# Attention: the second half of a generation group is issued behind the first scores of its loop, and its two copies one addition or exponential later

## The chip, the cores and the metric

The kernel runs on the eight cores of one Trainium2 chip. Each core computes 2,048 of the 16,384 output positions (a quarter of one of the two sequences) and there is no traffic between cores. The metric is the device time in microseconds (us) of the slowest core, and the median over runs is what is compared.

The engines are TensorE (PE in the rows, its weight loads PEld), VectorE (DVE), ScalarE (ACT), GpSimd (POOL) and SyncE (SP), which issues DMAs here.

## The reference

One layer of a hybrid encoder. Two token mixers read the same normalised input: a gated MLP that mixes positions in chunks of 128, and a latent attention with 8 heads over all 8,192 positions of the sequence. Their outputs are gated, merged and projected, and a gated MLP with a short convolution follows. What matters here is the attention:

```
kv = (rms_norm(c_kv, kv_norm_g) @ w_ukv).reshape(B, S, N_HEADS, QK_NOPE + V_DIM)
k_nope, v = kv[..., :QK_NOPE], kv[..., QK_NOPE:]
...
s = jnp.einsum('bqhd,bkhd->bhqk', q_blk, k).astype(jnp.float32) * scale
p = jax.nn.softmax(s, axis=-1).astype(v.dtype)
return jnp.einsum('bhqk,bkhd->bqhd', p, v)
```

Keys and values of a head are not stored for all heads: they are made ("generated") from the normalised latent `kvnT` (256 x 8,192) while the attention runs.

## The kernel before

The program has five parts, one after the other: keys (latent and rotary key, up to 430 us of the profile), queries, attention (475 to 1840 us), the gated mixer and merge, and the last MLP. The change is in the attention.

**Steps.** The attention runs 1,024 steps n. A head h has 128 steps: two blocks of 64, one for each half of the core's 2,048 queries, and in a block each step kt takes 128 keys against 1,024 queries. For step n:

- S(n), `scores(n)`: six matmuls on TensorE, lines 689 to 694, into two PSUM banks. Each is on half of the array's rows, so they run in pairs.
- E(n): one exponential on ScalarE (line 959, 128x1024) into one of six buffers of P. In an even step that is six or more back it waits for the addition that frees its buffer.
- A(n), n even, `add_pair(n)`: VectorE adds the P of steps n and n+1 to a float32 sum, 128x2048 (line 1222). It needs E(n) and E(n+1). At the start of a block it is a copy (line 1425).
- V1 and V2, `values_1` and `values_2`: the products with the values, lines 709/710 and 718/719, into banks 4 and 5.

**Groups.** Keys and values of a head come in 16 groups g of 512 positions. A group has a first half, `make_1` (lines 727, 733, array rows split low and high), and a second half, `make_2` (lines 746, 749), which adds the other part of the 256-long sum with the roles of the two halves of the array swapped. Then two copies take it out of PSUM: K, `k_out`, on ScalarE (the keys, 128x512, line 959) and C, `v_out`, on VectorE (the values, line 1416). I name them by their step: C(546) is the copy of the group whose loop is n = 546. After K, SyncE swaps halves of the keys with two DMAs for use eight or more steps later.

Groups 4 to 15 of head 0 come every four steps from n = 4. For each later head they come every 6 and 8 steps in turn, from step 72 of the head before (g0, eight steps into its second block) to step 176 counted the same way (g15). So g8 has its loop at the very first step of the new head and g9 at the step of the block's sums:

```
return 4 * (g - 3) if h == 0 else 128 * (h - 1) + 72 + 7 * g // 2 * 2
```

**PSUM.** Banks 4 and 5 hold the outputs. The other six are a ring of three slots of two banks, shared by scores, groups and the sums of a block (`TURN`, `USER`, `ring`). Before a user writes a slot, `slot_free` waits for the reader of the user three back. In a loop n with a group the users are: group, S(n+3), S(n+4), and then S(n+5), which gets the slot of the group and waits for both K and C. S(n+3) waits for E(n+1), S(n+4) for E(n+2).

**Order on the engines.** It is written out by hand, a loop of n = 0, 2, 4, ... on each engine, and each engine works strictly in its order. TensorE: first half of the group, sums of the block before, S(n+3), V1 of n-2 and n-1, second half, S(n+4), V2 of n-2 and n-1. ScalarE: E(n), K two exponentials after the loop's step, and at a block's end a copy of bank 4 (`take_a`) and the logarithm and exponential for 1/sum (`inverse`). VectorE: C, then at a block's start the fold of the old sum (`fold`, line 1222, 128x1024) and a copy of bank 5 (`take_b`, line 1440), then A(n), then once per block the scaling (`normalise`). V1 of the first step of a block waits for `take_a` and `take_b`. The block's sums (lines 754, 755) are made in the loop at step 70 of the count (step 6 of the next block).

I call the end of a head's first block odd (n = 64, 192, ...) and that of its second even (n = 128, 256, ...). The first group of a head, g0, has its loop eight steps after an odd end; g8 has its own at an even one.

Of the kernel before, what the change touches and what calls it, by code (L numbers as in the profile page):

```python
# [91 lines left out]
def build():  # L92
# [236 lines left out]
    GEN_AT = {gen_step(h, g): (h, g) for h in range(H) for g in range(16) if h > 0 or g > 3}  # L329
# [150 lines left out]
    def pe_prog(e):  # L480
# [255 lines left out]
        def make_2(h, g):  # L736
            gs = slice(g * 512, (g + 1) * 512)
            bk, bv = ring("g", 16 * h + g)
            e.wait_ge(k_h1, 16 * h + g + 1)
            e.wait_ge(w_h1, 16 * h + g + 1)  # L740
            inst = None
            for c in range(2):
                for j in (0, 1) if c == 0 else (2, 3):
                    kk = slice(g * 512 + j * 128, g * 512 + (j + 1) * 128)
                    for cc in range(2):
                        inst = e.matmul(PB[bv][:, j * 128:(j + 1) * 128], lhsT=kvnT[LO, cc, kk], rhs=wkv[LO, cc, 1024 + h * 128:1152 + h * 128], start=False, stop=(cc == 1), skip_group_check=True)
                if c == 1:
                    inst.then_inc(w_mm, 1)
                inst = e.matmul(PB[bk], lhsT=wkv[HI, c, h * 128:(h + 1) * 128], rhs=kvnT[HI, c, gs], start=False, stop=(c == 1), skip_group_check=True)  # L749
            inst.then_inc(k_mm, 1)  # L750
# [12 lines left out]
        for n in range(0, N_ALL, 2):  # L763
            if n in GEN_AT:
                make_1(*GEN_AT[n])
            if n in SUM_AT:
                slot_free("b", SUM_AT[n])
                sums(SUM_AT[n], *ring("b", SUM_AT[n]))
            if n + 3 < N_ALL:
                scores(n + 3)  # L770
            if n > 0:
                values_1(n - 2)
                values_1(n - 1)
            if n in GEN_AT:
                make_2(*GEN_AT[n])
            if n + 4 < N_ALL:
                scores(n + 4)
            if n > 0:
                values_2(n - 2)
                values_2(n - 1)  # L780
# [176 lines left out]
    def act_prog(e):  # L957
# [139 lines left out]
        def k_out(h, g):  # L1097
            i = 16 * h + g
            e.wait_ge(k_mm, i + 1)
            act(KT[:, g * 512:(g + 1) * 512], PB[ring("g", i)[0]], AF.Identity).then_inc(k_ev, 1)  # L1100
# [17 lines left out]
        for n in range(N_ALL):  # L1118
            b, kt = divmod(n, 64)
            h = b // 2  # L1120
            ba, bb = ring("s", n)
            e.wait_ge(p_sa, n + 1)
            e.wait_ge(p_s, n + 1)
            if n >= NP:
                e.wait_ge(p_pv, n - NP + 1)
                e.wait_ge(p_v2a, n - NP + 1)
                e.wait_ge(p_acc, (n - NP) // 2 + 1)
            act(Pb[n % NP], psum[:, ba * 512:(ba + 2) * 512], AF.Exp, scale=rstdk[:, kt * 8 + h:kt * 8 + h + 1]).then_inc(p_exp, 1)
            if n - 2 in GEN_AT:
                k_out(*GEN_AT[n - 2])  # L1130
            if b > 0 and kt == 2:
                take_a(b - 1)
            if n - 3 in SUM_AT:
                inverse(SUM_AT[n - 3], ring("b", SUM_AT[n - 3])[0])
# [75 lines left out]
    def dve_prog(e):  # L1210
# [239 lines left out]
            v_out(0, g)  # L1450
        for n in range(0, N_ALL, 2):
            b, kt = divmod(n, 64)
            if n in GEN_AT:
                v_out(*GEN_AT[n])
            if kt == 0 and b > 0:
                fold(b - 1)
                take_b(b - 1)
            add_pair(n)
            if n - 6 in SUM_AT:
                normalise(SUM_AT[n - 6])  # L1460
        fold(2 * H - 1)
# [446 lines left out]
```

## Time and profile before

| | |
|---|---|
| median of 3 runs | 2862.2 us (2857.48 to 2975.96) |
| the profiled execution's own time | 2863.1 us |
| span of its slowest core, core 2 | 2861.6 us (cores 2841.6 to 2861.6) |
| granted TensorE clock, mean of core 2 | 0.964 |
| busy share of the span: PE, DVE, ACT, POOL | 88%, 71%, 58%, 17% |
| attention, 500 to 1800 us: same | 94 to 96%, 90 to 95%, 83 to 87%, near 0 |
| instructions | 58,710 |

All rows are of core 2. Matmuls are pipelined: a row gives each a length of 0.38 us while they are issued 0.215 us apart in pairs, so a busy TensorE still has room. "Idle before" is the time an engine sat idle in front of an instruction, and behind the arrow stands what ended it. A granted clock of 1.00 is 2.4 GHz, 0.50 is 1.2 GHz.

### The profile page before, as it was taken

The numbers are of one execution on the slowest core, as the hardware profiler recorded it, in microseconds if no ns is written. First come the engines' busy times: TensorE is split into PE (matmuls) and PEld (weight loads), VectorE is DVE, ScalarE is ACT, GpSimd is POOL, SyncE is SP. The second block draws the span as 40 slices with busy tenths as digits, with TensorE's granted clock in tenths as the row PEclk, the third lists the DMA queues.
The fourth block names the chain that finished last, engine by engine and source line by source line (L and its number), as shares of the span: only waits on it lengthen the run. The fifth ranks groups of instructions, "written<-read, shape, count | busy, mean of one in ns | idle before, by whom it ended". The sixth has DMA issues, their size and how long they took to land.

```text
span 2861.6 us, 58710 instructions; the slowest of 8 cores (2841.6 to 2861.6 us)
## 1 busy us (share of the span) xinstructions
PE 2525.0 (88%) x19562; PEld 1249.5 (44%) x19562; DVE 2023.9 (71%) x1789; ACT 1650.3 (58%) x1815; POOL 484.5 (17%) x431
## 2 busy tenths in 40 slices
PE   3876777999999999999999999798599989989989
PEld 1332235555454554545455454344244434444434
DVE  3766685999999999999999999745111157734871
ACT  2753573888888888888888888632011124412430
POOL 3632170000000000000000000024222223421440
PEclk9998897999999999999999999899799999999999
DMA  8853102000000000000000003110733234574645
GB/s 137 128 131 126 41 1 52 18 16 16 11 16 11 17 15 13 17 11 15 13 17 17 11 15 68 29 50 1 103 30 30 44 82 55 72 113 86 74 65 120
DMA packets 152138, 134.75 MB, mean 47 GB/s; under 512 B 42672, under 2 KB 131888, under 8 KB 151600
## 3 DMA queue, kind: packets, MB, share of 16 engines
q0 software_dynamic: 100480, 66.89, 18.3%
q1 hardware_dynamic: 51376, 64.11, 7.8%
q8 instruction: 176, 2.88, 0.4%
q14 instruction: 106, 0.87, 0.1%
HBM read 159.57 MB, written 13.11 MB: 60 GB/s over the span
## 4 chain that ended last, share of the span: by engine, by line
PE 44%; DVE 36%; issue 10%; DMA 5%; ACT 4%; POOL 1%; DVEq 1%; SPq 0%; ACTq 0%; POOLq 0%
DVE big L1222 27%; PE psum L319 25%; DVE big L1213 5%; PE psum L949 5%; ACT big L959 4%; DMA big<-wup 2%; PE psum L689 2%; PE psum L709 2%; PE psum L693 2%; PE psum L691 2%; PE psum L718 2%; DVE big L1306 1%; DMA big<-wC 1%; DVE big L1416 1%; DMA big<-posp 1%
## 5 line engine op out<-in xcount | busy, mean ns | idle before, releaser
L959 ACT ACTIVATE big<-psum,big 128x1024 bf16<-128x1024 f32 (+3 forms) x1143 | 1197.5, 1113 | 353.6 <-PE psum L319 281.9
L319 PE MATMUL psum<-big 128*128 128x512 bf16 (+3 forms) x5510 | 1049.1, 346 | 222.8 <-ACT big L959 47.9
L1222 DVE TENSOR_TENSOR big<-big 128x2048 f32<-128x2048 bf16 (+4 forms) x558 | 1195.6, 2145 | 65.7 <-ACT big L959 13.3
L319 PEld LDWEIGHTS psum<-big 128*128 128x128 bf16 x5510 | 464.5, 99 | 795.1 <-issue 316.6
L959 ACT ACTIVATE big<-psum 128x1024 bf16<-128x1024 f32 (+7 forms) x461 | 318.3, 713 | 587.6 <-PE psum L319 428.0
L689 PE MATMUL psum<-big 64*128 64x512 bf16 x1024 | 386.4, 377 | 38.9 <-DVE big L1416 25.6
L1222 DVE TENSOR_TENSOR big<-psum,big 128x512 f32<-128x512 f32 (+2 forms) x170 | 96.2, 600 | 416.0 <-ACT big L959 228.3
L690 PE MATMUL psum<-big 64*128 64x512 bf16 x1024 | 389.6, 380 | 0.0
L692 PE MATMUL psum<-big 64*128 64x512 bf16 x1024 | 386.4, 377 | 0.0
L694 PE MATMUL psum<-big 64*128 64x512 bf16 x1024 | 386.3, 377 | 0.0
L693 PE MATMUL psum<-big 64*128 64x512 bf16 x1024 | 385.8, 377 | 0.0
L691 PE MATMUL psum<-big 64*128 64x512 bf16 x1024 | 385.7, 377 | 0.0
L1213 DVE SCALAR_TENSOR_TENSOR big<-psum,big 128x1023 f32<-128x1023 f32 (+5 forms) x435 | 355.4, 842 | 34.9 <-ACT big L959 11.8
L1639 POOL TENSOR_TENSOR big<-big 128x512 bf16<-128x512 f32 (+7 forms) x227 | 257.5, 1151 | 545.3 <-DVE big L1222 246.6
L709 PE MATMUL psum<-big 64*128 64x512 bf16 x1024 | 304.9, 378 | 25.9 <-DVE big L1440 25.3
L718 PE MATMUL psum<-big 64*128 64x512 bf16 x1024 | 305.2, 378 | 0.7 <-PE psum L710 0.7
L710 PE MATMUL psum<-big 64*128 64x512 bf16 x1024 | 305.3, 378 | 0.0
L719 PE MATMUL psum<-big 64*128 64x512 bf16 x1024 | 305.3, 378 | 0.0
L1645 POOL DMA_DIRECT2D big<-wC x8 | 4.2, 562 | 1309.0 <-PE psum L749 1309.0
L959 ACT ACTIVATE big<-big 128x512 f32<-128x512 f32 (+6 forms) x182 | 146.0, 819 | 92.9 <-DVE big L1222 53.6
L689 PEld LDWEIGHTS psum<-big 64*128 64x128 bf16 x1024 | 96.1, 94 | 201.6 <-issue 147.6
L709 PEld LDWEIGHTS psum<-big 64*128 64x128 bf16 x1024 | 95.8, 94 | 133.5 <-issue 37.1
(97 smaller groups left out, 2262.2 us busy)
## 6 DMA issues: line engine op xcount, KB each, us to landing
big<-wup POOLq DMA_DIRECT2D x44, 512.0 KB, 6.3
big<-big SPq DMA_DIRECT2D x320, 64.0 KB, 2.0
big<-xkv POOLq DMA_DIRECT2D x12, 1024.0 KB, 18.7
big<-wdn POOLq DMA_DIRECT2D x16, 704.0 KB, 8.8
big<-xkv SPq DMA_DIRECT2D x4, 2048.0 KB, 9.5
big<-xq SPq DMA_DIRECT2D x4, 2048.0 KB, 17.9
out<-big SPq DMA_DIRECT2D x16, 512.0 KB, 8.0
xn_keep<-big SPq DMA_DIRECT2D x4, 1024.0 KB, 10.1
```

The lines of the kernel that those rows point to most:

```text
L319: inst = e.matmul(out, lhsT=l, rhs=rh, start=(i == 0), stop=(i == len(pairs) - 1))
L689: e.matmul(sa, lhsT=RT[LO, ks], rhs=QR[LO, h, qx], start=True, stop=False, skip_group_check=True)
L690: e.matmul(sb, lhsT=RT[HI, ks], rhs=QR[HI, h, qx], start=True, stop=False, skip_group_check=True)
L691: e.matmul(sa, lhsT=KT[LO, ks], rhs=QN[LO, h, qa], start=False, stop=False, skip_group_check=True)
L692: e.matmul(sb, lhsT=KT[HI, ks], rhs=QN[HI, h, qc], start=False, stop=False, skip_group_check=True)
L693: e.matmul(sa, lhsT=KX[LO, ks], rhs=QX[LO, h, qx], start=False, stop=True, skip_group_check=True).then_inc(p_sa, 1)
L694: e.matmul(sb, lhsT=KX[HI, ks], rhs=QX[HI, h, qx], start=False, stop=True, skip_group_check=True).then_inc(p_s, 1)
L709: e.matmul(PB[4], lhsT=VV[LO, ks], rhs=Pb[n % NP][LO, 0:512], start=first, stop=False, skip_group_check=True).then_inc(p_v1a, 1)
L718: e.matmul(PB[5], lhsT=VV[LO, ks], rhs=Pb[n % NP][LO, 512:1024], start=False, stop=end, skip_group_check=True).then_inc(p_v2a, 1)
L959: return e.activation(out=out, in_=in_, func=func, **kw)
L1213: return e.scalar_tensor_tensor(out=out, in0=in0, scalar=scalar, in1=in1, op0=op0, op1=op1)
L1222: return e.tensor_tensor(out=out, in0=in0, in1=in1, op=op)
```

## The change

The second half of a group moves up on TensorE, from behind the value products of the loop to directly behind S(n+3). K moves from behind E(n+2) to behind E(n+3). C moves from in front of everything in loop n to behind A(n).

```diff
@@ -768,11 +768,11 @@
             if n + 3 < N_ALL:
                 scores(n + 3)
+            if n in GEN_AT:
+                make_2(*GEN_AT[n])
             if n > 0:
                 values_1(n - 2)
                 values_1(n - 1)
-            if n in GEN_AT:
-                make_2(*GEN_AT[n])
             if n + 4 < N_ALL:
                 scores(n + 4)
@@ -1126,8 +1126,8 @@
             act(Pb[n % NP], psum[:, ba * 512:(ba + 2) * 512], AF.Exp, scale=rstdk[:, kt * 8 + h:kt * 8 + h + 1]).then_inc(p_exp, 1)
-            if n - 2 in GEN_AT:
-                k_out(*GEN_AT[n - 2])
+            if n - 3 in GEN_AT:
+                k_out(*GEN_AT[n - 3])
             if b > 0 and kt == 2:
                 take_a(b - 1)
@@ -1450,12 +1450,12 @@
         for n in range(0, N_ALL, 2):
             b, kt = divmod(n, 64)
-            if n in GEN_AT:
-                v_out(*GEN_AT[n])
             if kt == 0 and b > 0:
                 fold(b - 1)
                 take_b(b - 1)
             add_pair(n)
+            if n in GEN_AT:
+                v_out(*GEN_AT[n])
             if n - 6 in SUM_AT:
                 normalise(SUM_AT[n - 6])
```

How it moves VectorE's work is seen around an even block end, the first one (n = 128). `w_mm` is signalled by the second half of the group, `p_exp` by the exponentials, `p_v2a` by the value products. Before, from the copy of g7 (n = 120) to the scaling:

```order
L1416 CAST big<-psum 128x512 [waits w_mm]
L1222 TENSOR_TENSOR big<-big 128x2048 [waits p_exp,p_acc] x4
L1416 CAST big<-psum 128x512 [waits w_mm]
L1222 TENSOR_TENSOR big<-big 128x1024 [waits p_acc,p_sum]
L1440 COPY big<-psum 128x512 [waits p_v2a,p_o]
L1425 CAST big<-big 128x2048 [waits p_exp,p_fold]
L1222 TENSOR_TENSOR big<-big 128x2048 [waits p_exp,p_acc] x2
L1416 CAST big<-psum 128x512 [waits w_mm]
L1222 TENSOR_TENSOR big<-big 128x2048 [waits p_exp,p_acc] x4
L1222 TENSOR_TENSOR big<-big 128x1024 [waits p_inv,p_oca,p_oc]
```

and in the changed kernel, from the same copy:

```order
L1416 CAST big<-psum 128x512 [waits w_mm]
L1222 TENSOR_TENSOR big<-big 128x2048 [waits p_exp,p_acc] x3
L1222 TENSOR_TENSOR big<-big 128x1024 [waits p_acc,p_sum]
L1440 COPY big<-psum 128x512 [waits p_v2a,p_o]
L1425 CAST big<-big 128x2048 [waits p_exp,p_fold]
L1416 CAST big<-psum 128x512 [waits w_mm]
L1222 TENSOR_TENSOR big<-big 128x2048 [waits p_exp,p_acc] x3
L1416 CAST big<-psum 128x512 [waits w_mm]
L1222 TENSOR_TENSOR big<-big 128x2048 [waits p_exp,p_acc] x3
L1222 TENSOR_TENSOR big<-big 128x1024 [waits p_inv,p_oca,p_oc]
```

C of g8 stood in front of the fold and now stands behind it, the copy of bank 5 and the block's first copy of P. Every other C has moved behind one addition.

On TensorE, in the loop n = 8 (the same in every loop with a group): from S(n+3) to S(n+4), before,

```order
L689 MATMUL psum<-big 128x512 [waits p_exp]
L690 MATMUL psum<-big 128x512
L691 MATMUL psum<-big 128x512
L692 MATMUL psum<-big 128x512
L693 MATMUL psum<-big 128x512
L694 MATMUL psum<-big 128x512
L709 MATMUL psum<-big 128x512 [waits p_exp,p_v2a,p_pv]
L710 MATMUL psum<-big 128x512
L709 MATMUL psum<-big 128x512 [waits p_exp]
L710 MATMUL psum<-big 128x512
L746 MATMUL psum<-big 128x128 [waits k_h1,w_h1]
L746 MATMUL psum<-big 128x128 x3
```

and in the changed kernel:

```order
L693 MATMUL psum<-big 128x512
L694 MATMUL psum<-big 128x512
L746 MATMUL psum<-big 128x128 [waits k_h1,w_h1]
L746 MATMUL psum<-big 128x128 x3
L749 MATMUL psum<-big 128x512
L746 MATMUL psum<-big 128x128 x4
L749 MATMUL psum<-big 128x512
L709 MATMUL psum<-big 128x512 [waits p_exp,p_v2a,p_pv]
L710 MATMUL psum<-big 128x512
L709 MATMUL psum<-big 128x512 [waits p_exp]
L710 MATMUL psum<-big 128x512
```

The second half (L746, L749) has changed places with the two V1. S(n+4) and all behind it stand where they stood.

## Rows read from the trace of the kernel before

**Rows 1.** Waits in the attention, 475 to 1841 us: us in total, times, longest.

```profile
DVE big L1416 <- PE psum L746: 50.5, 27, 4.7
PE psum L689 <- DVE big L1416: 25.6, 56, 1.0
PE psum L709 <- DVE big L1440: 25.3, 15, 2.4
```

**Rows 2.** Chain of waits through C(546): start us, us, what.

```profile
1208.87 1.94 DVE big L1222
...
1211.08 0.14 DVE big L1416
...
1211.68 2.29 DVE big L1222
...
1214.06 2.30 DVE big L1222
```

**Rows 3.** Timeline of TensorE, first matmuls of S(525) and S(527): start us, us.

```profile
1179.09 0.38 PE L689 MATMUL psum<-big 64*128 64x512 bf16 x1
...
1181.24 0.38 PE L689 MATMUL psum<-big 64*128 64x512 bf16 x1
```

**Rows 4.** Timeline of VectorE around C(328), behind an odd block end.

```profile
913.23 4.69 DVE L1222 TENSOR_TENSOR big<-big 128x2048 f32<-128x2048 bf16 x2
920.97 0.69 DVE L1416 CAST big<-psum 128x512 bf16<-128x512 f32 x1 [3.05 <-PE psum L746]
921.58 8.21 DVE L1222 TENSOR_TENSOR big<-big 128x2048 f32<-128x2048 bf16 x4
```

**Rows 5.** Timeline of VectorE at an even block end, n = 512.

```profile
1163.63 0.68 DVE L1416 CAST big<-psum 128x512 bf16<-128x512 f32 x1
1164.23 1.22 DVE L1222 TENSOR_TENSOR big<-big 128x1024 f32<-128x1024 f32 x1
1165.37 0.68 DVE L1440 COPY big<-psum 128x512 f32<-128x512 f32 x1
```

**Rows 6.** TensorE there: S(515), last value product, S(517), V1(512), S(521).

```profile
1161.38 0.38 PE L689 MATMUL psum<-big 64*128 64x512 bf16 x1
...
1163.79 0.38 PE L719 MATMUL psum<-big 64*128 64x512 bf16 x1
1164.46 0.37 PE L689 MATMUL psum<-big 64*128 64x512 bf16 x1 [0.30 <-DVE big L1416]
...
1166.30 0.37 PE L709 MATMUL psum<-big 64*128 64x512 bf16 x1 [1.01 <-DVE big L1440]
...
1172.44 0.39 PE L689 MATMUL psum<-big 64*128 64x512 bf16 x1
```

**Rows 7.** Timeline of TensorE, first matmul of S(329).

```profile
915.44 0.39 PE L689 MATMUL psum<-big 64*128 64x512 bf16 x1
```

**Rows 8.** Timeline of ScalarE, E(329) and E(330).

```profile
916.57 1.11 ACT L959 ACTIVATE big<-psum,big 128x1024 bf16<-128x1024 f32 x1 [1.86 <-PE psum L694]
...
919.66 1.10 ACT L959 ACTIVATE big<-psum,big 128x1024 bf16<-128x1024 f32 x1
```

**Rows 9.** Chain of waits, E(523) to A(522).

```profile
1178.84 1.11 ACT big L959
...
1180.11 2.30 DVE big L1222
```

**Rows 10.** Timeline of ScalarE, E(521).

```profile
1174.76 1.11 ACT L959 ACTIVATE big<-psum,big 128x1024 bf16<-128x1024 f32 x1
```

**Rows 11.** Stretches: length, busy PE, PEld, DVE, ACT, POOL, PEclk, DMA share, GB/s.

```profile
567.30:570.70 3.40, 3.40 (x18) 1.50 (x20) 3.23 (x2) 0.99 (x2) 0.00 (x0) 0.50 0.00 0
...
1591.30:1594.70 3.40, 3.40 (x18) 1.49 (x20) 3.24 (x2) 0.97 (x2) 0.00 (x0) 0.50 0.00 0
```

**Rows 12.** Timeline of ScalarE, K(8) and K(12) of head 0.

```profile
489.62 0.60 ACT L959 ACTIVATE big<-psum 128x512 bf16<-128x512 f32 x1 [0.95 <-PE psum L749]
...
495.19 0.60 ACT L959 ACTIVATE big<-psum 128x512 bf16<-128x512 f32 x1 [0.95 <-PE psum L749]
```

## The prediction, made before the changed kernel was run

> **What bounds the kernel now.** I read the waits of the attention stretch first, since the change touches nothing else. There VectorE waits 50.5 us for TensorE in front of its copy C, 27 times, and TensorE waits 25.6 us for C in front of the scores and 25.3 us for the copy at a block's end in front of the values [rows 1]. The chain through one group then shows the common case: A(544) starts at 1208.87, C(546) at 1211.08, A(546) at 1211.68, A(548) at 1214.06 [rows 2]. VectorE never stops there: C is issued 2.21 after an addition, the addition 0.60 after C, the next 2.38 to 2.40 later. So VectorE sets the pace, and C adds only 0.41. TensorE has a little room: 2.15 from S(525) to S(527) [rows 3] against VectorE's 2.39, and about 0.44 for each half of a group. ScalarE takes 1.0 per exponential back to back, 0.5 more with K. Where VectorE does wait is after a block's end: before C(328) it sat idle 3.05 us [rows 4].
>
> **The change, part by part.** No work is added or removed, and no DMA moves on its own queue; SyncE's copies of K follow K a little later and are needed many steps after. What matters is who waits for C and K: S(n+5), which takes the group's PSUM slot, and everything behind it on TensorE.
>
> *The new loop (main cost).* After the change C follows A(n), and A(n+4) needs the exponential of S(n+5), which needs C. Step by step: 2.21 from A(n) to C [rows 2]; 0.69 for C [rows 4]; 0.15 from its end (C(512), 1163.63 + 0.68) to S(517) at 1164.46 [rows 5, 6]; 1.13 from S(329) at 915.44 to E(329) at 916.57 [rows 7, 8]; 1.11 for it; 0.16 from the end of E(523), 1178.84 + 1.11, to A(522) at 1180.11 [rows 9]. Sum 5.45. VectorE alone would need 2.21 + 0.60 + 2.39 = 5.20. Before, two additions lay between C and A(n+4), 4.8 us, so the same 3.24 from C's start were covered. Now the cover is 3.0 and the rest shows: I take 0.24 per group. It holds where VectorE sets the pace: g2 to g7 and g11 to g15 of each of seven heads, 77 groups, +18.5. Nothing slower stands in the loop: TensorE from S(n+5) to the next such S takes 3 x 2.15 + 0.9 = 7.4 in a period of 7.8, and K comes some 2 us ahead of C. Bounds: 0 where one of these latencies overlaps, 0.4 if a wait of several semaphores costs twice its 0.16; 0 to +31.
>
> *Odd block end, then the first group of a head (gain).* C(328) no longer stands in front of A(328). E(329) ends at 917.68, the addition before ends at 917.92 (913.23 + 4.69) [rows 4, 8], so A(328) starts at 918.0 and not 921.6. It gives most back at once: E(330) starts at 919.66 [rows 8], so E(331) at 920.66 at best, and A(330) at 921.9 against 921.58 + 2.38 = 924.0. K(328) now stands behind E(331), 921.66 to 922.26; S(333) 922.4, E(333) 923.5 to 924.65, A(332) 924.8 against 926.4. The next group pays its loop but is copied behind an addition and no longer behind the block's scaling, where it cost 0.59 and not 0.41. About 1.5 is left, seven times: -10.5.
>
> *Even block end (second cost).* Here three things meet: C(512) at 1163.63, the fold at 1164.23, the copy of PSUM at 1165.37 [rows 5]. TensorE's trail comes first. S(n+5) will start 3.05 after A(n); followed through four pairs (4 x 2.15, 0.44 for the first half, 0.90 for the first half and the second are 9.96 after A(504) for S(515)), against A(510) 7.84 after A(504). So S(515) stands 2.1 behind A(510), where A(510) was at 1163.63 - 2.21 = 1161.42 and S(515) at 1161.38 [rows 6], level with it. The last value product of the block starts 2.41 after S(515), 1163.79 [rows 6], and ends 0.38 later. Take A(510) as fixed at 1161.42: it ends at 1166.3, the copy can start at 1166.5 and not 1165.37, the block's first copy 0.6 later at 1167.1, C(512) 1.14 later (as fold to copy) at 1168.2, done 1168.9, S(517) at 1169.1 and not 1164.46. The values of the new block stood behind the PSUM copy and now stand behind S(517) too. They started at 1166.30 [rows 6]; at 1169.1 + 0.65 they are 3.4 late. S(521), 1172.44, is 3.4 late. Its exponential was 2.32 behind it, as K(518) blocked ScalarE (E(521) at 1174.76 [rows 10]); now 1.13: 1.2 back. K then stands in front of the logarithm that frees the next scores: 0.5 lost. The rest of that chain is as before, 3.1 from E(521) to E(522), as E(329) to E(330) [rows 8]. A(522) comes 3.4 - 1.2 + 0.5 = 2.7 late, seven times: +18.9, and 0.4 for the group behind. Bounds: 1.2 each if TensorE does not trail, 3.4 if ScalarE gives nothing back; 8 to 24.
>
> *Clock.* At odd block ends TensorE idled up to 2.4 us before the values [rows 1]. After five of the eight such ends the granted clock then read 0.50, the first at 567.3, the last at 1591.3 [rows 11]: 1.2 GHz for 3.4 us, half of it lost, 1.7 on the path. With TensorE trailing by 2.6, that wait shrinks to 0.5: -8.5. At even ends its wait grows to 2.9 (1166.2 to 1169.1), long enough to do the same: by the same five in eight, 7 x 5/8 x 1.7 = +7.4. Bounds: 0 to 11.9 for the second.
>
> *Head 0.* Groups come every 4 steps and ScalarE blocks at K: 489.62 to 495.19 is 5.57 per group [rows 12]. Now S, E (1.13), K (1.0 later, 0.6 long), 0.15, S(n+5) are 2.88, and TensorE needs 2.15 + 0.44 to the next S: 5.47. Eleven times 0.10: -1.1.
>
> **Sum.** 18.5 - 10.5 + 18.9 + 0.4 - 8.5 + 7.4 - 1.1 = +25.1 on the profiled execution's own 2863.1 us, which is 0.9 above the median of 2862.2. That gives 2888, 0.9% slower: less than the 2% that a measurement of this kernel can tell from no change.
>
> **Rivals.** *VectorE's waits simply go.* Its busy share is the one that sets the pace, and the 50.5 us in front of C [rows 1] all end on the second half that is moved up. If nothing takes their place: 2863.1 - 50.5 = 2813. The Trainium skill points this way (Perfetto Trace Analysis, Optimization Strategy): find the gaps of the most contended engine and have what they wait for start sooner. Against it: the gaps in rows 4 are closed by E(331) and S(333) within two additions. Chance 0.03.
>
> *Faster, as the copies stay hidden.* If S(n+5) to A(n+4) overlaps enough to come under 5.20, and the even ends do not lose because TensorE does not trail, only the odd ends, their clock and head 0 are left: -20.1, 2843. It decides at 0.25 us in the loop and at TensorE being level with A(510). The loop is made of latencies seen one at a time, which speaks for it; TensorE's order, which puts S(n+5) behind C, speaks against. Chance 0.11.
>
> *Loop hidden, even ends lost.* 2888 - 18.5 = 2870. Chance 0.16. *All of it worse*: clock down at all seven even ends and 0.4 per group, +4.5 and +12.3: 2905. Chance 0.10. The forecast as worked out: 0.60.
>
> **How the numbers follow.** The likeliest case gives 2888, with its own range of 2876 to 2900. The range of 2862 to 2906 takes in the case of 2870 and most of the worst one and leaves out the two faster cases (0.14) and some 0.03 above. Over 2% faster is below 2805, beyond the bare removal of all waits: 0.01. Over 2% slower is above 2919, beyond the worst case: 0.02. Within 2%: 0.97.
>
> **What would show it.** The wait of VectorE before L1416 for TensorE falls from 50.5 us to under 10, and additions wait for ScalarE instead, some 0.2 us each at about 77 places and more behind block ends. TensorE's wait for L1416 at L689 rises from 25.6 us to 50 or more, near 3 us at each even block end and under 1 elsewhere. Groups in mid-head take 7.8 and 10.2 us, not 7.6 and 10.0. The clock is at 0.50 no more after odd ends and is so after even ones. K no longer waits for L749. I am wrong if additions stay back to back through a group, or if the addition behind an even block end's sums comes no later than now.

## The result, and the profile after

| | before | changed |
|---|---|---|
| median of 4 runs, us | 2859.8 | 2901.0 (2895.8 to 2906.4) |
| ratio, 95% interval | | 1.0148 (1.0133 to 1.0163) |
| profiled execution's own time, us | 2863.1 | 2900.1 |
| its slowest core, core 2 in both, us | 2861.6 | 2898.5 |
| attention on core 2 (first scores to end of last addition), us | 1365.2 | 1405.5 |
| same, all cores | 1364.9 to 1367.5 | 1395.9 to 1411.0 |

One of the four executions of the kernel before fell into a slower state at a lower granted clock (2976.0 us; the other three have a median of 2857.5), as executions of other kernels did, and all ratios and the times below are those of the fast executions, where a kernel had any.

The change makes the kernel 1.5% slower: 2901 us where 2888 was forecast, inside the range. The attention grew by 40.3 us on core 2, where the terms of the sum came to 25.1. The parts around it took 3.4 us less in this execution than in the one before, without any edit there.

The head of the page of the changed kernel, core 2:

```profile
span 2898.5 us, 58710 instructions; the slowest of 8 cores (2863.0 to 2898.5 us)
## 1 busy us (share of the span) xinstructions
PE 2534.7 (87%) x19562; PEld 1254.5 (43%) x19562; DVE 2022.1 (70%) x1789; ACT 1680.5 (58%) x1815; POOL 486.7 (17%) x431
...
PE 58%; DVE 19%; issue 9%; ACT 8%; DMA 4%; POOL 1%; SPq 0%; DVEq 0%; ACTq 0%; POOLq 0%
```

The work is the same. The last line is the chain that ended last, over the whole kernel. Before, it read:

```profile
PE 44%; DVE 36%; issue 10%; DMA 5%; ACT 4%; POOL 1%; DVEq 1%; SPq 0%; ACTq 0%; POOLq 0%
```

VectorE held 36% of it and now holds 19%, TensorE went from 44% to 58%. So VectorE no longer sets the pace alone.

The pace itself is in the 16 copies that open a block (line 1425), first and last start. Before, then changed:

```profile
L1425 DVE CAST big<-big x16: 1214/1216/1227, 478.2 to 1762.2; 128x2048 f32<-128x2048 bf16 x16
```

```profile
L1425 DVE CAST big<-big x16: 1216/1218/1228, 480.3 to 1804.1; 128x2048 f32<-128x2048 bf16 x16
```

Fifteen blocks took 1284.0 us and now take 1323.8, 2.65 us more each.

The waits of the changed kernel in the attention, 475 to 1880 us (us in total, times, longest), which answer to [rows 1]:

```profile
DVE big L1222 <- ACT big L959: 91.3, 155, 2.3
PE psum L689 <- DVE big L1416: 75.5, 94, 2.7
DVE big L1416 <- PE psum L746: 12.9, 16, 1.4
DVE big L1440 <- PE psum L718: 9.9, 8, 1.4
PE psum L709 <- DVE big L1440: 5.7, 8, 1.0
ACT big L959 <- PE psum L749: 2.2, 2, 1.5
```

VectorE's wait in front of C fell from 50.5 us to 12.9, and in its place stand 91.3 us in which additions wait for ScalarE (7.5 before). TensorE's wait for C rose from 25.6 to 75.5, and its wait for the copy of bank 5 fell from 25.3 to 5.7.

**The loop in mid-head.** The group n = 532 of the changed kernel: VectorE, then the matmul L689 that opens S(537), then ScalarE:

```profile
1209.09 4.69 DVE L1222 TENSOR_TENSOR big<-big 128x2048 f32<-128x2048 bf16 x2 [0.35 <-ACT big L959]
1213.70 0.68 DVE L1416 CAST big<-psum 128x512 bf16<-128x512 f32 x1
1214.30 2.28 DVE L1222 TENSOR_TENSOR big<-big 128x2048 f32<-128x2048 bf16 x1
1216.94 4.69 DVE L1222 TENSOR_TENSOR big<-big 128x2048 f32<-128x2048 bf16 x2 [0.35 <-ACT big L959]
...
1214.53 0.37 PE L689 MATMUL psum<-big 64*128 64x512 bf16 x1 [0.31 <-DVE big L1416]
...
1215.65 3.34 ACT L959 ACTIVATE big<-psum,big 128x1024 bf16<-128x1024 f32 x3 [0.31 <-PE psum L694]
```

A(532) starts at 1211.49 (the second of the two in the first row), C(532) 2.21 later, S(537) 0.83 after C, E(537) 1.12 after that, and A(536) at 1216.94. From A(532) to A(536) it is 5.45 us, the sum of the prediction. The medians over all cores of g1 to g7 and g10 to g15 are 5.44 to 5.53; before they were 4.78, with C in front of A(n) and so outside that stretch (5.20 with it).

**The even block end, n = 512.** VectorE, TensorE (S(515), S(517), V1(512)) and ScalarE of the changed kernel, which answer to [rows 5, 6]:

```profile
1174.14 4.69 DVE L1222 TENSOR_TENSOR big<-big 128x2048 f32<-128x2048 bf16 x2 [0.35 <-ACT big L959]
1179.00 1.23 DVE L1222 TENSOR_TENSOR big<-big 128x1024 f32<-128x1024 f32 x1 [0.17 <-DVE big L1222]
1181.58 0.69 DVE L1440 COPY big<-psum 128x512 f32<-128x512 f32 x1 [1.35 <-PE psum L718]
1182.18 1.22 DVE L1425 CAST big<-big 128x2048 f32<-128x2048 bf16 x1
1183.32 0.68 DVE L1416 CAST big<-psum 128x512 bf16<-128x512 f32 x1
...
1178.64 0.38 PE L689 MATMUL psum<-big 64*128 64x512 bf16 x1
...
1184.15 0.37 PE L689 MATMUL psum<-big 64*128 64x512 bf16 x1 [2.73 <-DVE big L1416]
1184.79 0.38 PE L709 MATMUL psum<-big 64*128 64x512 bf16 x1
...
1181.59 0.60 ACT L959 ACTIVATE big<-psum 128x512 f32<-128x512 f32 x1 [2.08 <-PE psum L719]
1182.08 1.11 ACT L959 ACTIVATE big<-psum,big 128x1024 bf16<-128x1024 f32 x1
1183.08 0.60 ACT L959 ACTIVATE big<-psum 128x512 bf16<-128x512 f32 x1
```

A(510) starts at 1176.54, so S(515) stands 2.10 behind it, C(512) 6.78, S(517) 7.61 and V1(512) 8.25. VectorE waits 1.35 for the last value products before it can copy bank 5. The three rows of ScalarE are `take_a`, E(515) and K(512). K ends at 1183.68, C at 1184.00: C releases S(517), but K is only 0.3 ahead of it. That matters below.

**The clock.** Stretches of the changed kernel (columns as in [rows 11]; the clock is the number before the last two):

```profile
1359.60:1363.00 3.40, 3.40 (x20) 1.49 (x18) 3.04 (x2) 1.62 (x2) 0.00 (x0) 0.50 0.16 41
1383.50:1386.90 3.40, 3.40 (x20) 1.46 (x16) 2.74 (x2) 1.11 (x1) 0.00 (x0) 0.50 0.02 5
1537.10:1540.50 3.40, 3.40 (x19) 1.46 (x16) 2.97 (x2) 1.44 (x2) 0.00 (x0) 0.50 0.16 39
1561.00:1564.40 3.40, 3.40 (x20) 1.49 (x18) 2.65 (x2) 1.11 (x1) 0.00 (x0) 0.50 0.02 5
567.30:570.70 3.40, 2.73 (x26) 1.41 (x26) 3.30 (x3) 3.40 (x5) 0.00 (x0) 1.00 0.00 0
```

At 567 us, where the kernel before had its first fall [rows 11], the clock now stays at 1.00, as it does behind every odd end. Behind even ends it falls to 0.50 (1.2 GHz) on core 2 at 656, 834, 1360, 1537 and 1715 us: five of seven. The second and fourth row are falls that I had not foreseen, 24 us behind the first ones. There are four of them on core 2. What TensorE did ahead of the one at 1383.5, its last value product of that stretch and its next scores, S(659):

```profile
1380.76 0.38 PE L719 MATMUL psum<-big 64*128 64x512 bf16 x1
1383.13 0.37 PE L689 MATMUL psum<-big 64*128 64x512 bf16 x1 [2.00 <-DVE big L1416]
```

It waited 2.0 us for C(654), the copy of g10, which stands behind the block's scaling and one addition. The same wait stands at g10 of every head, with a fall behind it (four of seven on core 2) or without.

**The last keys.** The changed kernel, GpSimd's load of the next part's weights and SyncE's last two swaps of keys, then S(956) on TensorE; below it S(956) of the kernel before:

```profile
1782.30 4.23 POOL L1645 DMA_DIRECT2D big<-wC  x8 [1347.82 <-PE psum L749]
...
1783.54 0.46 SPq L458 DMA_DIRECT2D big<-big  x1
1784.04 1.54 SPq L459 DMA_DIRECT2D big<-big  x1
...
1793.48 0.37 PE L689 MATMUL psum<-big 64*128 64x512 bf16 x1 [2.08 <-DMA big<-big]
```

```profile
1750.19 0.37 PE L689 MATMUL psum<-big 64*128 64x512 bf16 x1 [0.97 <-DMA big<-big]
```

The load waits for the second half of the last group, which moved up. The swaps wait for K, which moved back. Before, the load was 0.2 us ahead of the swaps (1740.96 and 1741.17); now it is 1.2 ahead. The wait was there before as well: 0 to 2.7 us on the eight cores, and 0.5 to 2.6 in the changed kernel. On core 2 it grew by 1.1.

### The profile page after: what moved, and what is told of

The parts are those of the page before. It is cut to its first block, busy times and chain, and to the rows that moved or that the text cites. A ratio compares the mean times of both kernels' runs of the same rounds, so it can differ in the third digit from the quotient of the medians.

```text
span 2898.5 us, 58710 instructions; the slowest of 8 cores (2863.0 to 2898.5 us)
## 1 busy us (share of the span) xinstructions
PE 2534.7 (87%) x19562; PEld 1254.5 (43%) x19562; DVE 2022.1 (70%) x1789; ACT 1680.5 (58%) x1815; POOL 486.7 (17%) x431
## 4 chain that ended last, share of the span: by engine, by line
PE 58%; DVE 19%; issue 9%; ACT 8%; DMA 4%; POOL 1%; SPq 0%; DVEq 0%; ACTq 0%; POOLq 0%
PE psum L319 26%; DVE big L1222 10%; ACT big L959 8%; PE psum L949 5%; PE psum L689 5%; DVE big L1213 5%; PE psum L693 4%; PE psum L691 4%; PE psum L718 4%; PE psum L709 4%; DVE big L1416 2%; DMA big<-wup 1%; DVE big L1306 1%; DMA big<-wC 1%; DMA big<-big 1%
## 5 line engine op out<-in xcount | busy, mean ns | idle before, releaser
L959 ACT ACTIVATE big<-psum,big 128x1024 bf16<-128x1024 f32 (+3 forms) x1143 | 1231.7, 1108 | 453.7 <-PE psum L319 276.9
L689 PE MATMUL psum<-big 64*128 64x512 bf16 x1024 | 388.2, 379 | 96.6 <-DVE big L1416 75.5
L689 PEld LDWEIGHTS psum<-big 64*128 64x128 bf16 x1024 | 96.5, 94 | 265.3 <-issue 196.3
L949 PE MATMUL psum<-big 128*128 128x512 bf16 x672 | 147.6, 379 | 0.0
```

Source lines behind the costliest of these rows:

```text
L689: e.matmul(sa, lhsT=RT[LO, ks], rhs=QR[LO, h, qx], start=True, stop=False, skip_group_check=True)
L959: return e.activation(out=out, in_=in_, func=func, **kw)
```

## The experiments

The theory: the late C costs a loop in mid-head and a late start of the values at even block ends, and the second half that moves up gives some back. The first rival: the second half or K is what costs. The second: one place (the even end) carries nearly all. In the table a head is the 128 steps between two block-opening copies, taken where no clock fall lies in it (heads 1 to 6); falls are the stretches at 0.50 in the attention of one core, of the profiled execution.

| kernel | ratio to before, interval | attention, us | head without falls | falls per core |
|---|---|---|---|---|
| before | 1 | 1365 to 1368 | 169.5 | 5 to 7 |
| changed | 1.0148 (1.0133 to 1.0163) | 1396 to 1411 | 174.0 to 174.8 | 4 to 13 |
| e1_c_front | 1.0012 (0.9986 to 1.0037) | 1366 to 1377 | 169.7 to 170.3 | 4 to 11 |
| e2_g8_front | 1.0113 (1.0086 to 1.0141) | 1388 to 1404 | 173.7 to 174.5 | 0 to 9 |
| e3_mid_late | 1.0169 (1.0141 to 1.0197) | 1413 to 1419 | none | 12 to 14 |
| e4_c_alone | 1.0174 (1.0143 to 1.0205) | 1414 to 1421 | 177.0 to 177.7 | 1 to 6 |
| e5_half_alone | 0.9996 (0.9961 to 1.0031) | 1355 to 1358 | 168.6 to 169.0 | 6 to 8 |
| e6_best | 0.9913 (0.9885 to 0.9940) | 1343 to 1345 | 167.5 to 168.1 | 2 to 4 |
| e7_g8_both | 1.0069 (1.0039 to 1.0099) | 1382 to 1388 | 172.4 to 173.2 | 2 to 6 |
| e8_weights_late | 1.0124 (1.0106 to 1.0143) | 1399 to 1408 | 174.0 to 174.8 | 6 to 12 |
| e11_mid_front_again | 1.0144 (1.0118 to 1.0169) | 1404 to 1408 | 172.7 | 14 to 17 |
| e10_two_later | no interval | 1810 to 1835 | none | 75 to 86 |

A fall costs 1.5 to 1.7 us by the pairs in the traces: head 3 of the changed kernel takes 174.2 without and 177.3 with two, 1.55 each, and steps 638 to 650, across an even end, take 23.06 with one on core 2 where steps 510 to 522 take 21.38 without. The Trainium skill (TensorE: Matmul & The Clock Gate, HAM oscillation) puts the loss at half of the time spent at the lower clock. For these stretches of 3.4 us that makes 1.7, an estimate from the page's rule, and the traces come close to it.

**C back in front, the rest as changed.**

```diff
@@ -1452,2 +1452,4 @@
             b, kt = divmod(n, 64)
+            if n in GEN_AT:
+                v_out(*GEN_AT[n])
             if kt == 0 and b > 0:
@@ -1456,4 +1458,2 @@
             add_pair(n)
-            if n in GEN_AT:
-                v_out(*GEN_AT[n])
```

> The change with VectorE's copy C put back in front of its loop; second half and K stay where the change puts them. Theory (the loss is C's place: the loop of 5.45 us from one addition to the one four steps later, and C of g8 behind fold, copy and first copy of P at even block ends): no loop, additions four steps apart take 4.78 us in mid-head as before, the even ends lose nothing, and the earlier second half even brings C of g0 0.4 us and C of g9 0.7 us forward in seven heads: 2860 - 9 = about 2851, ratio to before near 0.997. Rival (the loss comes from the second half standing in front of the value products, or from K one exponential later): stays near the changed kernel, 2890 to 2901, ratio 1.010 to 1.015.

2866.7 us, ratio 1.0012. Nearly the whole loss is gone, so it comes with C: the rival of the second half falls. But I had expected the kernel to be faster than before, and it isn't. ScalarE and S(517) at the even end show why:

```profile
1166.75 0.60 ACT L959 ACTIVATE big<-psum 128x512 f32<-128x512 f32 x1 [2.08 <-PE psum L719]
1167.24 1.11 ACT L959 ACTIVATE big<-psum,big 128x1024 bf16<-128x1024 f32 x1
1168.24 0.60 ACT L959 ACTIVATE big<-psum 128x512 bf16<-128x512 f32 x1
...
1169.09 0.37 PE L689 MATMUL psum<-big 64*128 64x512 bf16 x1 [2.50 <-ACT big L959]
```

K(512) now stands behind E(515), and E(515) behind `take_a`, which waits 2.08 us for the last value product. So S(517) comes 5.29 us behind S(515) (3.08 before [rows 6]) though C is early. K one exponential later has a price of its own, at this one place.

**Only C of g8 in front of the fold.**

```diff
@@ -1452,2 +1452,4 @@
             b, kt = divmod(n, 64)
+            if n in GEN_AT and kt == 0:
+                v_out(*GEN_AT[n])
             if kt == 0 and b > 0:
@@ -1456,3 +1458,3 @@
             add_pair(n)
-            if n in GEN_AT:
+            if n in GEN_AT and kt > 0:
                 v_out(*GEN_AT[n])
```

> The change, but C of g8 (the group at the even block end) is put in front of the fold again; all other C stay behind their addition. Theory: V1 of the new block no longer stands behind S(n+5) that waits for this C, so the chain behind an even end is 2.3 us shorter, seven times (-16), TensorE's wait there falls from 2.9 to about 1 us and the granted clock no longer falls to 0.50 behind it or 24 us later (up to nine falls of 1.6 us each on the profiled core, -14): 2871, ratio 1.004. The loop of 5.45 stays. Rival (even ends cost little, the loop is nearly all): 2890 or more, ratio 1.011 or more.

2894.1 us, ratio 1.0113: 7 us better than the changed kernel where 30 were expected, a miss. Again S(517) stands 5.29 behind S(515), held by K. A head without falls gained only 0.2 to 0.3 us.

**Both copies of g8 in their old places.** The same edit, and K of g8 behind E(n+2) again:

```diff
@@ -1128,3 +1128,5 @@
-            if n - 3 in GEN_AT:
+            if n - 2 in GEN_AT and kt == 2:
+                k_out(*GEN_AT[n - 2])
+            if n - 3 in GEN_AT and kt != 3:
                 k_out(*GEN_AT[n - 3])
```

> The change, with both copies of g8 back in their old places: C in front of the fold and K in front of the copy of bank 4; all other groups as in the change. The runs before showed that C of g8 alone brought 0.2 us per head where the clock stayed up, as K, one exponential later, now stands behind the copy of bank 4, which waits for the last value products: S(517) came 5.3 us behind S(515) either way. Theory (both copies hold S(n+5) and the new block's values behind it): S(517) comes 3 us behind S(515) and V1(512) 4 and not 6 us, 2.0 us per head against the kernel with C of g8 in front (-14), and the clock stays up at even ends: 2870 to 2880, ratio 1.003 to 1.007. Rival (the even end is lost to TensorE's trail behind VectorE alone, not to the two copies): as with C alone in front, 2887 to 2895.

2877.5 us, ratio 1.0069: inside what was expected, at the upper end of the ratio. ScalarE at the even end, K(512), `take_a`, and six exponentials from E(515) on:

```profile
1161.58 0.60 ACT L959 ACTIVATE big<-psum 128x512 bf16<-128x512 f32 x1 [0.52 <-PE psum L749]
1163.15 0.60 ACT L959 ACTIVATE big<-psum 128x512 f32<-128x512 f32 x1 [0.97 <-PE psum L719]
1163.64 6.13 ACT L959 ACTIVATE big<-psum,big 128x1024 bf16<-128x1024 f32 x6
```

K is out of the way before `take_a`. S(517) comes 2.6 us behind S(515) and V1(512) 4.0. A head without falls takes 1.3 us less than with C of g8 alone in its old place, where 2.0 was expected, and there are 2 to 6 falls per core. Two conditions of nearly equal lateness held S(517), and undoing one showed the other: C of g8 alone brought 7 us, 10 by the ratios, and both copies 23. With both undone 0.7% of loss remains; what is still late there are the C of all other groups.

**C late at the 77 mid-head groups only, and its complement.** MID is g2 to g7 and g11 to g15 of heads 1 to 7:

```diff
@@ -1452,2 +1453,4 @@
             b, kt = divmod(n, 64)
+            if n in GEN_AT and not (GEN_AT[n][0] > 0 and GEN_AT[n][1] in MID):
+                v_out(*GEN_AT[n])
             if kt == 0 and b > 0:
@@ -1456,3 +1459,3 @@
             add_pair(n)
-            if n in GEN_AT:
+            if n in GEN_AT and GEN_AT[n][0] > 0 and GEN_AT[n][1] in MID:
                 v_out(*GEN_AT[n])
```

> The change, but C stands behind its addition only for g2 to g7 and g11 to g15 of heads 1 to 7 (77 groups), and in front for all others. Theory: the loop of 5.45 costs 0.24 each at these 77, +18.5 against the kernel with C in front everywhere, and TensorE trails VectorE at even ends, +1 each; at odd ends TensorE no longer idles and the clock no longer falls, -8.5: 2868, ratio 1.003. Rival (loop hidden, all is at block ends): as the kernel with C in front everywhere or below, 2845 to 2852.

2910.1 us, ratio 1.0169: a clear miss of 2868. The loop is there (A(n) to A(n+4) 5.45 in g4 to g7 and g11 to g15), and it costs what it should. What I hadn't counted is what it leaves behind. TensorE reaches the block's end behind VectorE, so VectorE waits for the last value products (A(510) to A(512) takes 5.80, before 4.54) even where C of g8 is early; K stands behind `take_a`; and the clock fell 12 to 14 times per core. There is also a place that the changed kernel doesn't have: at g2, the first late C behind an early one, S(n+5) waits 2.2 to 2.5 us for C, and on core 2 five of the 12 falls follow it.

The complement has C in front at the 77 groups and late at all others. It was run twice. The first run, e9_mid_front, gave 2946.8 us beside 2922.5 for the kernel before on the same chip, above the 2862 to 2872 that was expected, and no ratio. The second, e11_mid_front_again, on another chip, gave the time.

> The change, with C put back in front for g2 to g7 and g11 to g15 of heads 1 to 7 only (77 groups); around both block ends and in head 0 everything is as in the change. It is the complement of the kernel with only these C late. Theory: no loop of 5.45 in mid-head (-0.25 at 77 places, -19), TensorE level with VectorE when a block ends, so VectorE does not wait for the last value products (A(512) 4.6 and not 5.6 us after A(510), -10), and fewer falls of the clock; what stays is the loss of about 1.5 us per head from both copies at the even end, offset by the gain at the odd end: 2862 to 2872, ratio 1.000 to 1.004. Rival (the block ends carry nearly all of the loss): 2885 or more, ratio 1.009 or more.

> The same kernel as e9_mid_front (the change, with the copies C of the 77 groups in the middle of the heads in front of the addition again), timed once more, since the chip of that run was slower as a whole. My theory: the loop through VectorE's queue is gone from mid-head (four steps between additions 4.78 us in place of 5.45 by the trace of e9), while the even block ends keep their loss, so that the kernel stands between the changed one and the one before: ratio to before 1.000 to 1.006, 2860 to 2877 us, with clock falls behind the even block ends. Rival, that the 77 mid-head groups carry none of the loss: ratio as the changed kernel's, 1.013 to 1.016, 2897 to 2906 us.

2899.3 us, ratio 1.0144: the time of the changed kernel and the number of the rival, where I had expected 1.000 to 1.006, a miss. The rival's reason, that the 77 groups carry nothing, does not hold. The loop is gone here too (4.78 in all mid-head groups), so by the first count 18.5 us should have come back. Two things took them. Waits of core 4 in its attention, then VectorE at n = 146 to 148:

```profile
PE psum L691 <- DVE big L1418: 42.5, 22, 2.9
DVE big L1418 <- PE psum L748: 34.2, 31, 3.1
```

```profile
677.95 2.29 DVE L1224 TENSOR_TENSOR big<-big 128x2048 f32<-128x2048 bf16 x1 [0.35 <-ACT big L961]
681.65 0.69 DVE L1418 CAST big<-psum 128x512 bf16<-128x512 f32 x1 [1.41 <-PE psum L748]
682.26 2.28 DVE L1224 TENSOR_TENSOR big<-big 128x2048 f32<-128x2048 bf16 x1
```

After the late C of g8, g9 and g10 TensorE runs behind VectorE, and the first C that stands in front again finds its second half not done: 1.41 us at this place, and VectorE's wait before C is 34.2 us in all against 12.9 in the changed kernel. The rest went into the clock: with the wait for bank 5 back at odd ends there were falls behind odd ends, even ends and the g10 place, 14 to 17 per core. Head 1, where core 4 has no fall, takes 172.7 and not 174.3, 1.6 better, which would be 11 us for seven heads; the mean core has 16 falls and not 10, and six at 1.65 are 10 us. So the costs of the late C don't add over the places: each of the two halves alone gives the full loss. They are not a clean division of it, though. Each half has places where a late C follows an early one or the other way round, with waits of their own (2.2 to 2.5 us in one, 1.41 in the other), and no run separates what these cost.

**C late alone, second half and K as before.** The diff is the last hunk of the change.

> One part of the change alone: C behind the addition, second half and K where they were before. Theory: loop and even ends are as in the changed kernel; only the start of a head's first group gains less, as K still waits for the late second half: 2900 to 2908, ratio 1.014 to 1.017. Rival (second half or K carry the loss): 2865 or less, ratio under 1.002.

2908.9 us, ratio 1.0174, at the upper edge of what was expected. The account behind it was too narrow: heads without falls take 177.0 to 177.7, 3 us more than in the changed kernel, so the other two moves are a help to the late C all over a head. That the time is so near the changed kernel's goes with fewer falls, 1 to 6 per core against 4 to 13.

**The second half alone, C and K as before.** The diff is the first hunk of the change.

> The second half alone moved up; K and C where they were before. Theory (its early end only feeds K and C sooner, and nothing waits for it in the place it took): K and C of g0 come 0.4 us and those of g9 0.45 us sooner in seven heads, and in head 0 a group takes 5.2 and not 5.57 us, eleven times 0.37: about -10, 2850, ratio 0.9965. The even end stays as before: S(517) 3.1 us behind S(515). Rival (the second half in front of the value products delays them and costs): 2865 or more.

2854.7 us, ratio 0.9996 with an interval that holds both 1 and the expected value. The trace is plainer: the attention is 1355 to 1358 us, 9 less than before, 5 of it in the first head (169.0 to 170.7 against 174.1 to 175.8) and 0.6 to 0.9 in a later one without falls. So the second half earlier is a small gain that the whole time hardly shows.

**C one more addition later, in loop n + 2.**

```diff
@@ -1456,4 +1456,4 @@
             add_pair(n)
-            if n in GEN_AT:
-                v_out(*GEN_AT[n])
+            if n - 2 in GEN_AT:
+                v_out(*GEN_AT[n - 2])
```

> The change, with C one more addition later (behind A(n+2)) in every group: the suspected path made longer by one addition. Theory: A(n+4) waits for C, S(n+5) and E(n+5) in a row, so the time from A(n) to A(n+4) grows by the whole addition, from 5.45 to 7.84 us; some 112 groups times 2.4 on top of the changed kernel's 2901, plus block ends: 3150 to 3200, ratio about 1.10 to 1.12. Rival (S(n+5) is not on VectorE's path, the loss is at block ends and in the clock): an addition later costs little, under 2920.

3314.7 us, the median of two executions, beside 2922.5 for the kernel before on the chip of e9_mid_front: more than the 3150 to 3200 that were expected. VectorE of core 6:

```profile
1323.97 0.68 DVE L1416 CAST big<-psum 128x512 bf16<-128x512 f32 x1
1327.21 3.43 DVE L1222 TENSOR_TENSOR big<-big 128x2048 f32<-128x2048 bf16 x2 [2.55 <-ACT big L959]
```

The addition behind C now waits for the whole rest of the loop: 3.24 us from C's start to it, which is the prediction's 0.69 + 0.15 + 1.13 + 1.11 + 0.16. The rival, that one place more costs as little as the first, falls. In the medians A(n) to A(n+4) is 7.83 in g10 as expected and 7.97 to 8.47 at the other mid-head groups, and each core has 75 to 86 clock falls. At about 1.6 us each they would be 120 to 140 us, which is of the size of the time above the expectation. That is an estimate, and no run separates it; some stretches on these cores were also granted 0.81.

**The weights held until the last swaps have landed.** Otherwise the changed kernel:

```diff
@@ -1714,2 +1714,4 @@
         e.wait_ge(w_mm, 16 * H)
+        e.wait_ge(d_kx[0], 16 * 16 * H)
+        e.wait_ge(d_kx[1], 16 * 16 * H)
         wload(wCb, wC_d[:, 0:2048], 8, d_wC)
```

> The changed kernel, with the load of the mixer's weights (8 DMAs of 512 KB on GpSimd's queue) held until the last swap of keys has landed. Theory: in the changed kernel the load starts at the second half's end and K two exponentials of time later, so the last two swaps (64 KB each) share the DMA engines with it and S(956) waits 2.7 us for them on the profiled core; without the load they land in 2 to 3 us and nothing waits: -2 to -6 on the slowest core, 2895 to 2899. The wait must be gone from the profile; the time may lie within the interval. Rival (the wait is for K, not for the DMA engines): the wait of 2.7 us stays.

2897.1 us, ratio 1.0124, as expected, though its interval still touches that of the changed kernel. In the trace TensorE's wait for the swaps is gone on all cores (0.5 to 2.6 us in the changed kernel), and the last head takes 168.5 or 168.6 us on each, where the changed kernel had 165.9 to 171.3 and 170.8 on core 2. As the kernel before had such waits too, the gain is in part one that it could have had.

**What the runs point to.** The second half up, K and C in their old places, but C late for g0 of heads 1 to 7 (the group behind an odd end, where the trace of before had VectorE idle 3.05 us [rows 4]) and for n = 4 of head 0, and the weights held. Of its diff against the kernel before, the first hunk of the change and the two waits of the last experiment are left out here:

```diff
@@ -329,2 +329,3 @@
+    LATE = {4} | {n for n in GEN_AT if GEN_AT[n][0] > 0 and GEN_AT[n][1] == 0}
@@ -1452,3 +1453,3 @@
-            if n in GEN_AT:
+            if n in GEN_AT and n not in LATE:
                 v_out(*GEN_AT[n])
@@ -1458,2 +1459,4 @@
             add_pair(n)
+            if n in LATE:
+                v_out(*GEN_AT[n])
```

> Second half moved up, K as before, C behind its addition only where VectorE waits for the scores behind an odd block end (g0 of heads 1 to 7, and the first group of head 0), C in front elsewhere; the load of the mixer's weights on GpSimd's queue is held until the last swap of keys has landed. Theory: -10 as with the second half alone, another 1.5 us per head from g0 (-10), 1.7 in head 0 and about 1 from the weights: 2838 to 2842, ratio 0.992 to 0.994. Rival (a C behind its addition always costs its loop, also at g0, or the earlier additions only wait for the next exponential): 2850, no better than the second half alone.

2839.7 us, ratio 0.9913 (0.9885 to 0.9940): faster than both, by more than the expected 0.992 to 0.994, which the interval holds. No run separates its three parts. Its block-opening copies, core 0:

```profile
L1426 DVE CAST big<-big x16: 1212/1215/1227, 472.1 to 1732.1; 128x2048 f32<-128x2048 bf16 x16
```

Fifteen blocks take 1260.0 us, 24.0 less than on core 2 of the kernel before and 63.8 less than on that of the changed one.

## Why the prediction was right, and where it was not

The time lay inside the range, and the direction and the two main costs held: the late C closes a loop over three engines, and at the even ends it holds the new block's values. The case of slower with all terms, chance 0.60, is the one that the traces show, but the time is 13 us above its centre and by its number nearer to the rival in which all of it is worse (2905). That rival had a loop of 0.4 more per group, which did not come, and more falls of the clock, which did, though at another place than it said. So the mechanism was right in its main parts, and that the time still lay in the range is owed to the bounds that were set wide for the rivals. The sum itself was 15 us short. Point by point:

| term, core 2 | predicted | measured |
|---|---|---|
| the loop, per mid-head group | 5.45 against 5.20 | 5.45 |
| odd end | -1.5 each | -1.35, A(326) to A(332) |
| even end, A(510) to A(522) | +2.7 each | +2.69 (21.38 against 18.69) |
| S(515), S(517) behind A(510) | 2.1, 7.7 | 2.10, 7.61 |
| head 0, first 64 steps | -1.1 | -1.3 |
| clock | -1.1 | about +6.6 |
| key swaps and weights | 0 | +1.1 |
| not assigned | | about +6 |
| sum | +25.1 | +40.3 |

*The loop* is right to 0.01 us, and e10_two_later shows its hidden part bare. *The even end* came out at the size that was worked out, but one of its parts was misjudged: I had K "some 2 us ahead of C" from mid-head, and at the even end it is only 0.3 ahead, as it had moved behind `take_a`. That didn't change the sum, but it decided e1_c_front and e2_g8_front.

*The clock* is the term that failed most. Its first half held: no fall behind any odd end, five of seven behind even ends. The step that failed is that the even ends are the only places where TensorE's wait grows long. I had written that its wait for C would be "under 1 elsewhere". At g1 it is 1.25, and at g10 it is 2.0, as C(n) there stands behind the scaling and an addition, and on core 2 four more falls follow. Nine falls against five, at 1.65, are +6.6 and not -1.1. The term had been summed from two kinds of places without going through the third.

*SyncE's copies.* "No DMA moves on its own queue" was true and not enough. What moved is their distance to a load on another queue at the end of the last head. On core 2 that is worth 1.1 us (a wait of 2.08 against 0.97); on cores 1 and 6 the wait is shorter than before. e8_weights_late takes away the whole wait, and with it the part that the kernel before had too.

*Head 0.* The sum is near by accident. The steady pace of its groups did not change: 16 steps take 22.4 before and 22.3 to 22.5 after, where I had 0.10 per group. The gain lies in its first 16 steps (23.2 to 21.0), and 0.8 was lost again in its fourth 16.

*What is left.* The 0.4 for g10 was not needed: where no fall follows, A(n-2) to A(n+4) takes what it took, as the loop gives 0.66 and C no longer stands behind the scaling in front of A(n), which took 0.65. About 6 us, 0.9 per head, is not assigned to a term. Some 3 us of it lie in mid-head, where single loops take longer than 5.45 (A(540) to A(544) 5.72), 1 at the odd ends and 1 in the last head. Why stays open.

*The signs.* VectorE's wait before C was to fall under 10 us and fell to 12.9. The others came: TensorE's wait for C at 75.5 where 50 or more was forecast, additions that wait for ScalarE, 2.7 us at each even end. In the working, the parts of "9.96" come to 9.94, and the 25.1 were added to the profiled execution's own time; on the scale of the median the forecast is 2887. Neither matters here.

*The rivals.* That VectorE's waits simply go (2813) fell, and the numbers are instructive: they did go, 50.5 to 12.9 us. The rule of the Trainium skill that was quoted for it (Perfetto Trace Analysis, Optimization Strategy) finds the right gaps, but here the trace goes against the sum that I drew from it: the same engine then waited 91.3 us for ScalarE, since its own copy had become what ScalarE's input waits for. That the copies stay hidden (2843) fell with the 5.45. That the loop is hidden and only the even ends are lost (2870) fell too, by the same 5.45 and by e3_mid_late, which has the loop and early C at the block ends and loses 1.7%.

The point on which the whole prediction was too simple is the adding up of places. e3_mid_late and e11_mid_front_again are two halves of the late C, and each loses 1.4 to 1.7%, as the whole does. As I read it, what they share is that TensorE trails: in the changed kernel S(547) starts 0.5 us ahead of A(544), before 2.4 us. Once that lead is lost at one place, the next block end, the next copy that needs the second half, or the clock charges for it. No run tests this reading by itself.

## What to carry to other kernels

- On engines that run in order, moving a small operation behind a long one to fill the engine's own gaps can close a loop: here VectorE's copy frees the PSUM slot, TensorE fills it, ScalarE reads it, and VectorE needs the result two additions on. Add up the loop from the rows, and compare it with the engine's own work in that period; here 5.45 against 5.20, and 2.55 us of wait when the cover was one addition shorter.
- Before a copy is moved, ask for every place, not only for the common one, what stands in the queue between its old and its new position. At the block ends there were a fold, a copy and a scaling, and K's one exponential included a wait of 2 us.
- A second, nearly as late condition behind the one that a trace names hides until the first is removed. A move that helps at one place (here g0) can be made for that place alone.

## What the hardware showed that I had not expected

- The granted clock fell to 0.50 after waits of TensorE of 2.0 us (g10), as it did after 2.4 to 2.7 us at block ends, but not every time: at the even ends of the changed kernel two of seven on core 2 had none, with the same order of work. Cores and executions differ: 4 to 13 falls per core in one execution of the changed kernel, and at about 1.6 us each these nine are the 15 us over which its attention spreads.
- Two kernels with the same time can differ in it: e4_c_alone had 1 to 6 falls per core and e3_mid_late 12 to 14, with the same ratio.
- Two swaps of 64 KB beside eight loads of 512 KB take 8.8 us from issue to landing when the loads are issued 1.2 us ahead, and already took 7.7 in the kernel before, with the loads 0.2 ahead; the median of all swaps is 2.0. In e8_weights_late, where the loads come later, they take 1.9 on core 0. So most of the stretch comes with the loads being there at all. The views are of the changed kernel's whole run, of its 1778 to 1796 us, and of 1740 to 1756 us of the kernel before (KB each, us from issue to landing):

```profile
big<-big SPq DMA_DIRECT2D x320, 64.0 KB, 2.0
```

```profile
big<-big SPq DMA_DIRECT2D x2, 64.0 KB, 8.8
```

```profile
big<-big SPq DMA_DIRECT2D x2, 64.0 KB, 7.7
```
